# Decoder layer with routed experts: two SBUF regions exchanged, and the first expert weights issued in another order

## The diff under test

The residual rows and the mixture exchange their regions: `x2` now stands in region 1, where slot A's w2 goes, and `mixT` in region 4, where slot B's w2 goes. Slot A's w2 is fetched tile by tile, each after the residual rows under it are stored and normed: tiles 0, 1 and 2 behind the stores of token tiles 3, 5 and 7, tile 3 behind the first w1 tile of slot B. The rest of slot B (w1 tiles 4 to 7, the biases, w2) waits for the index tables, where it waited for the first gather. The sort's semaphores are merged into two, which makes room for the four of the stores.

```diff
-        reg_p, reg_w, reg_kv, reg_h = region(big, 0), region(big, 1), region(big, 3), region(big, 4)
+        reg_p, reg_w, reg_kv, reg_h = region(big, 0), region(big, 4), region(big, 3), region(big, 1)
...
-        x2 = region(big, 4).rearrange("p (t n) -> p t n", t=NT)
-        mixT = region(big, 1).rearrange("p (k n) -> p k n", k=KD)
+        x2 = region(big, 1).rearrange("p (t n) -> p t n", t=NT)
+        mixT = region(big, 4).rearrange("p (k n) -> p k n", k=KD)
...
-        fin = [x2[:, t, :] for t in range(NT)]
+        fin = [region(big, 4)[:, t * D:(t + 1) * D] for t in range(NT)]
...
+            def first_w2(q):
+
+                sp.wait_ge(acc_out[q], 32)
+                sp.wait_ge(rms2_ready, 2 * q + 2)
+                sp.dma_start(w2q[0][q], w2_d[0, q]).then_inc(w2_in[q], 16)
             for t in range(NT):
                 sp.wait_ge(x2_done, 2 * (t + 1))
-                sp.dma_start(acc_d[t * P:(t + 1) * P, :], x2[:, t, :]).then_inc(acc_out, 16)
+                sp.dma_start(acc_d[t * P:(t + 1) * P, :], x2[:, t, :]).then_inc(acc_out[t // 2], 16)
                 sp.wait_ge(xn_ready, t + 1)
                 sp.dma_start(xn_d[t * P:(t + 1) * P, :], xn[t % 2]).then_inc(xn_out[t % 2], 16)
                 if t == 3:
...
                     load_bias(0, bias[0])
+                if t >= 3 and t % 2:
+                    first_w2(t // 2 - 1)
 
             sp.wait_ge(o_proj, 2 * NT)
-            for q in range(W2P):
-                sp.dma_start(w2q[0][q], w2_d[0, q]).then_inc(w2_in[q], 16)
 
             def load_last(k):
                 sp.wait_ge(w1_in[k], 16)
                 sp.dma_start(w1k[1][k], w1_d[NEXP - 1, k]).then_inc(w1_in[k], 16)
-            for k in range(4):
+            load_last(0)
+            first_w2(W2P - 1)
+            for k in range(1, 4):
                 load_last(k)
 
-            sp.wait_ge(xg_in[0], 16)
             for n in range(2):
                 sp.wait_ge(xn_out[n], 16 * NT // 2)
             sp.wait_ge(list_ready, 1)
+            sp.wait_ge(idx_ready, 1)
             for k in range(4, KD):
                 load_last(k)
             sp.wait_ge(bias_in, 16 * NG)
             load_bias(NEXP - 1, bias[1])
-
-            sp.wait_ge(acc_out, 16 * NT)
-            sp.wait_ge(rms2_ready, NT)
-            sp.wait_ge(xn_ready, NT)
             for q in range(W2P):
                 sp.wait_ge(w2_in[q], 16)
                 sp.dma_start(w2q[1][q], w2_d[NEXP - 1, q]).then_inc(w2_in[q], 16)
...
-            pool.wait_ge(acc_out, 16 * NT)
+            for q in range(W2P):
+                pool.wait_ge(acc_out[q], 32)
...
-            dve.tensor_scalar(perm, iota_e[0:32, :], rank_c, None, ALU.is_equal).then_inc(perm_ready, 1)
-            dve.wait_ge(perm_done, 1)
+            dve.tensor_scalar(perm, iota_e[0:32, :], rank_c, None, ALU.is_equal).then_inc(sort_ready, 1)
+            dve.wait_ge(sort_done, 2)
```

More of the change, by code:

```diff
@@ L932, in expert_half @@
         setup, order_in, tab_in, zero_out = sem("setup"), sem("order_in"), sem("tab_in"), sem("zero_out")
-        xn_out, acc_out = [sem("xn_out0"), sem("xn_out1")], sem("acc_out")
+        xn_out, acc_out = [sem("xn_out0"), sem("xn_out1")], [sem(f"acc_out{q}") for q in range(W2P)]
         o_proj, x2_done = sem("o_proj"), sem("x2_done")
@@ L937, in expert_half @@
         rank_done, rank_taken, place_ready, tab_out = (sem(n) for n in ("rank_done", "rank_taken", "place_ready", "tab_out"))
-        count_done, key_ready, key_done, perm_ready, perm_done, nb_ready, end_done, past_ready, blocks_done = (
-            sem(n) for n in ("count_done", "key_ready", "key_done", "perm_ready", "perm_done", "nb_ready", "end_done", "past_ready", "blocks_done"))
+        count_done, sort_ready, sort_done, past_ready, blocks_done = (
+            sem(n) for n in ("count_done", "sort_ready", "sort_done", "past_ready", "blocks_done"))
         time_ready, time_done, event_ready, event_done, rows_ready, list_ready = (
@@ L1282, in _ @@
             dve.drain()
-            dve.tensor_scalar(diag_k, ident[0:32, 0:32], key, None, ALU.mult).then_inc(key_ready, 1)
-            dve.wait_ge(key_done, 1)
+            dve.tensor_scalar(diag_k, ident[0:32, 0:32], key, None, ALU.mult).then_inc(sort_ready, 1)
+            dve.wait_ge(sort_done, 1)
             dve.tensor_scalar(more, bank[3][0:32, 0:32], key, None, ALU.is_gt)
@@ L1288, in _ @@
             dve.drain()
-            dve.tensor_scalar(perm, iota_e[0:32, :], rank_c, None, ALU.is_equal).then_inc(perm_ready, 1)
-            dve.wait_ge(perm_done, 1)
-            dve.tensor_copy(np_e, bank[2][0:32, 8:10]).then_inc(nb_ready, 1)
-            dve.wait_ge(end_done, 1)
+            dve.tensor_scalar(perm, iota_e[0:32, :], rank_c, None, ALU.is_equal).then_inc(sort_ready, 1)
+            dve.wait_ge(sort_done, 2)
+            dve.tensor_copy(np_e, bank[2][0:32, 8:10]).then_inc(sort_ready, 1)
+            dve.wait_ge(sort_done, 3)
             dve.tensor_copy(ends, bank[3][0:32, 64:67])
@@ L1473, in _ @@
             ins.then_inc(count_done, 1)
[L1474 to L1478, removed]
+            pe.wait_ge(sort_ready, 1)
+            pe.matmul(bank[3][0:32, 0:32], ones_f[:, 0:32], diag_k, start=True, stop=True).then_inc(sort_done, 1)
+            pe.wait_ge(sort_ready, 2)
+            pe.matmul(bank[2][0:32, 8:10], perm, nb_e, start=True, stop=True).then_inc(sort_done, 1)
+            pe.wait_ge(sort_ready, 3)
             pe.matmul(bank[3][0:32, 64:65], upto, nb_p, start=True, stop=True)
             pe.matmul(bank[3][:, 65:66], ones_f, nb_p, start=True, stop=True)
-            pe.matmul(bank[3][0:32, 66:67], follow, ex_p, start=True, stop=True).then_inc(end_done, 1)
+            pe.matmul(bank[3][0:32, 66:67], follow, ex_p, start=True, stop=True).then_inc(sort_done, 1)
             pe.wait_ge(past_ready, 1)
```

## The program it belongs to

```python
# h = rms_norm(x); two attention branches ya, yb; gates from h
mixed = sigmoid(ga) * ya + sigmoid(gb) * yb
x = x + mixed @ w_o
# experts, on xn = rms_norm(x)
top_vals, top_idx = lax.top_k(xn @ router_w + router_b, 4)
gates = softmax(top_vals)
# for each token and each of its experts e:
h = xn @ w1[e] + b1[e]            # w1[e]: 1024 x 2048, 8 MB
g, u = split(h); g = min(g, 7); u = clip(u, -7, 7)
act = g * sigmoid(1.702 * g) * (u + 1)
y = act @ w2[e] + b2[e]           # w2[e]: 1024 x 1024, 4 MB
x = x + sum(gates * y)
out = rms_norm(x)
```

## Where the time went without the edit

| what | value |
|---|---|
| median of three runs | 2749.7 us (2749.29 to 2752.17) |
| profiled execution, its own time | 2756.03 us |
| its span in the trace | 2753.8 us |
| TensorE matmul busy | 2501.9 us, 91% |
| mean granted TensorE clock | 0.944 of full speed |
| weight tiles of 1 MB, `big<-in_w` | 396 issues, 14.4 us median to landing |
| scatter into the slot table, 830 to 1240 us | 32 issues, 7.3 us median to landing |
| chain that ended last | PE 50%, DMA 10%, SPq 7% |

### One profiled run, no edit

The page is one execution under the profiler, slowest core; times in us unless marked ns, Lnnn a source line. Parts: engine busy times, 40 slices in busy tenths (PEclk is TensorE's granted clock), DMA queues, the critical chain, the costliest instruction groups (busy, mean ns, idle before and its releaser), DMA issues.

```text
span 2753.8 us, 56739 instructions
## 1 busy us (share of the span) xinstructions
PE 2501.9 (91%) x21774; PEld 1067.0 (39%) x21775; DVE 871.2 (32%) x2217; ACT 361.8 (13%) x919; POOL 509.2 (18%) x643
## 2 busy tenths in 40 slices
PE   8999899999999949879997997997997999989974
PEld 4644455644444513323332342332332333323421
DVE  4431456611012422222332332332332333323323
ACT  2000455410002300000000000000000000000002
POOL 0000000000001222212231222232231332322321
PEclk9999899999999969989998998998998999999987
DMA  4110000230014485999889969669529358374564
GB/s 145 61 46 0 8 9 1 64 113 23 15 67 144 139 300 192 392 398 361 335 326 390 359 222 393 213 215 385 194 55 375 88 197 308 94 274 144 173 246 145
DMA packets 148210, 523.90 MB, mean 190 GB/s; under 512 B 22064, under 2 KB 58576, under 8 KB 114224
## 3 DMA queue, kind: packets, MB, share of 16 engines
q1 hardware_dynamic: 116624, 484.27, 45.9%
q0 software_dynamic: 29280, 38.59, 7.1%
q10 hardware_dynamic: 2256, 0.39, 0.1%
HBM read 491.37 MB, written 32.54 MB: 190 GB/s over the span
## 4 chain that ended last, share of the span: by engine, by line
PE 50%; DMA 10%; SPq 7%; issue 2%; DVE 1%; POOL 0%; ACT 0%; DVEq 0%; ACTq 0%; POOLq 0%
PE xbank L1503 30%; PE xbank L1517 16%; DMA big<-in_w 8%; PE xbank L1455 3%; SPq L1051 3%; SPq L1041 2%; SPq L1046 1%; DMA acc_rows<-big 0%; DMA slot_rows<-big 0%; DVE big L1416 0%; PE xbank L1440 0%; PE xbank L1427 0%; POOL slot_rows L1078 0%; SPq L981 0%; DMA loop_s<-slot_rows,row_i 0%
## 5 line engine op out<-in xcount | busy, mean ns | idle before, releaser
L1503 PE MATMUL xbank<-big,loop_s 128*32 128x512 f32 x9280 | 1089.4, 616 | 145.2 <-DMA big<-in_w 140.0
L1503 PEld LDWEIGHTS xbank<-big,loop_s 128*32 128x32 f32 x9280 | 284.0, 112 | 856.3 <-issue 659.4
L1517 PE MATMUL xbank<-big,loop_s 128*32 128x256 f32 x9280 | 533.9, 382 | 9.9 <-issue 5.3
L1370 DVE TENSOR_TENSOR xbank<-xbank,biases 128x256 f32<-128x256 f32 x145 | 62.7, 432 | 1096.2 <-PE xbank L1517 1096.2
L1517 PEld LDWEIGHTS xbank<-big,loop_s 128*32 128x32 f32 x9280 | 289.4, 111 | 297.5 <-issue 106.3
L1165 ACT ACTIVATE loop_s<-loop_s 128x256 f32<-128x256 f32 x145 | 60.5, 417 | 1588.8 <-DVE loop_s L1382 1588.8
L1098 POOL DMA_INDIRECT acc_rows<-loop_s,idxs x145 | 232.0, 1600 | 122.6 <-POOL idxs L1095 111.5
L607 PE MATMUL pair<-big 128*128 128x512 f32 (+1 forms) x640 | 252.7, 550 | 0.0
L1095 POOL COPY idxs<-idx_all 128x1 int32 x145 | 47.6, 329 | 1019.2 <-ACT loop_s L1171 918.8
L1088 POOL DMA_INDIRECT loop_s<-xn_rows,idxg x148 | 148.1, 1001 | 121.4 <-POOL idxg L1085 109.9
L607 PEld LDWEIGHTS pair<-big 128*128 128x128 f32 x640 | 118.9, 190 | 114.0 <-issue 110.3
(11 more groups left out here) (229 smaller groups left out, 1679.6 us busy)
## 6 DMA issues: line engine op xcount, KB each, us to landing
big<-in_w SPq DMA_DIRECT2D x396, 1024.0 KB, 14.4
biases<-bias_rows SPq DMA_DIRECT2D x132, 96.0 KB
big<-in_x SPq DMA_DIRECT2D x16, 512.0 KB, 4.8
big<-in_w_in SPq DMA_DIRECT2D x4, 2048.0 KB, 7.9
big<-in_w_in SPq DMA_DIRECT2D x16, 512.0 KB, 3.9
big<-in_w_o SPq DMA_DIRECT2D x1, 4096.0 KB, 27.1
acc_rows<-big SPq DMA_DIRECT2D x8, 512.0 KB, 2.6
xn_rows<-big SPq DMA_DIRECT2D x8, 512.0 KB, 4.1
```

Source lines behind the costliest of these rows:

```text
L1503: ins = pe.matmul(up_bank[b][QB * c:QB * c + QB, :].rearrange("p (h k q) -> p h k q", h=2, q=QB), xT[b][:, QB * k:QB * k + QB], w1k[b][k]. ...
L1517: ins = pe.matmul(y_bank[b][QB * j:QB * j + QB, 0:DG], actT[b][:, QB * k:QB * k + QB], w2r[b][:, k, j * DG:(j + 1) * DG], start=(k == 0), ...
```

## Timing with the edit

The edit hardly moved the run time (-0.21%).

| | before | changed |
|---|---|---|
| median, 14 runs each | 2751.2 us (2749.29 to 2755.99) | 2746.15 us (2742.64 to 2751.95) |
| ratio | | 0.9979, 95% interval 0.9971 to 0.9987 |
| profiled execution, its own time | 2756.03 us | 2751.95 us |
| span in the trace | 2753.8 us | 2749.8 us |
| TensorE matmul busy | 2501.9 us | 2508.8 us |

The kernel became 5.05 us faster by the medians, about 0.2%. The code lines have moved: L1014 (w1 of slot B) is now L1019, L1010 (w2 of slot A) L1001, L1503 (up) L1507, L1517 (down) L1521.

A forecast was written before the change was run, and what follows sets the result against it. Where the change acts, transfers and latency, not TensorE, were taken to bound the kernel. 3.7 us (wait) and 3.0 us (slot table read) made 6.7 us: 2749.7 - 6.7 = 2743.0 us, predicted 2743 us, range 2735 to 2750.

The forecast's parts named there:

- The start of the loads: Between routing and the first expert blocks: the saturated stretch of loads starts about 6.7 us earlier.
- waiting for the tables and not for the gather: Second half of slot B starts when the index tables are ready, 995.61, no longer at 999.35: 3.7 us.
- a quicker read of the slot table: With less in the queues, slot table reads fall from 5.7 us towards 2.75 us: 3.0 us gained.
- The last scatter of routing: End of routing: left at 10.6 us; 3 us more if it shortened to the 7.3 us median.
- The gather under load: First gather competes with 4 MB of loads; nothing charged, as TensorE then waits for weights anyway.
- The opposite case of the prediction: Early w2 tiles delay routing's stores and scatters, gather falls behind 4 MB, first blocks free their slot late: about 2756 us; slower 0.09.
- the shift was taken over whole: After the saturated stretch: the landing at 1060.5 us and everything later shift with the loads' start, 6.7 us in all.

## Afterwards

### Why the prediction was right, and where a term was off

**The main cause.** The time follows the moment at which the second half of slot B's weights is issued, because behind it stands a stretch of transfers at about 400 GB/s, some 20 MB long, and TensorE waits at its end. In the trace the change moved that moment from 999.35 to 992.89 us and the fourth block by 4.5 us, the later ones by 2.7 to 7.1 us; the kernel took 2746.15 us instead of 2751.2. With only the start of those loads held back in the changed kernel, until the first gather had landed, it took 2748.89 us; until the second gather had landed, 2750.88 us, ratio 0.9999 (0.9990 to 1.0008): the gain gone with everything else of the change still in place. Beside them the changed kernel took 2746.86 us. Held back by 3.8 and 5.7 us against the index tables (4.49 and 6.41 us after their last copy began, for 0.69 us), the loads cost 2.0 and 4.0 us of median.

**The start of the loads: right.** The prediction had 6.7 us, 3.7 from waiting for the tables and not for the gather, and 3.0 from a quicker read of the slot table; the trace shows 6.46, of which 3.64 are the wait and 2.68 the read. From the last copy into the tables to the loads it is 0.69 us in the three traces of kernels that wait for the tables only, and 4.33 us before. The read took 5.73 us in the kernel before and 5.75 us with the wait alone changed, both with 8 MB of weights in the burst; in the four traces of kernels with two of those megabytes moved ahead it took 3.05, 2.54, 2.60 and 2.46 us. So the early tiles act through this small read, not through their own landing, which nothing waits for.

**The last scatter of routing: right to leave it alone.** The prediction left its 10.6 us unchanged. It took 10.62 and 9.21 us with 8 MB in the burst, and 9.75, 8.58, 9.04 and 10.48 us with 6 MB: scatter, with no gain that can be told. (The prediction spoke of 4 MB beside it; six loads of 1 MB stand in that burst.)

**The gather under load: right to charge nothing, though it slowed.** It took 2.75 us before and 6.45 us after, and the first up product began at 1000.78 where it began at 999.91. But before the end of the stretch TensorE stands for weights in any case, as the timeline of the changed kernel shows (in brackets the idle time of the engine before the instruction, and what ended it):

```profile
1000.78 14.35 PE L1507 MATMUL xbank<-big,loop_s 128*32 128x512 f32 x120 [8.82 <-DVE loop_s L1401]
...
1023.28 1.41 PE L1507 MATMUL xbank<-big,loop_s 128*32 128x512 f32 x8 [3.84 <-DMA big<-in_w]
...
1056.04 1.07 PE L1521 MATMUL xbank<-big,loop_s 128*32 128x256 f32 x16 [1.97 <-DMA big<-in_w]
```

The opposite case of the prediction, stores and scatters of routing delayed by the early tiles, a gather behind the whole 4 MB (10 us) and slow first blocks, did not come. The last scatter was issued at 974.67 and 970.64 us in the two traces of the changed kernel and at 973.94 before. The gather took 6.45 and 6.48 us in them, and in the second of them a weight load issued before it, at 989.39 us, landed 7.4 us later, near 996.8, after the gather, which had landed at 996.36. The Trainium skill, "DMA: Bandwidth & Descriptors", section "Queues, rings and completion order", says that each DMA engine takes turns between its rings, a packet at a time. By that rule a gather on its own queue is stretched but not put behind all that was issued before it; the trace agrees, with 996.36 us for the gather and 996.8 for the earlier load.

**The step that was mis-sized: the shift was taken over whole.** The prediction carried 6.7 us from the start of the loads to the end of the kernel; measured were 5.05 us by the medians. Its 2743.0 us stood on 2749.7 us, the median of three runs; with 14 runs the kernel before took 2751.2 us, so 1.5 of the 3.15 us between 2743.0 and 2746.15 are this base. Its range reached up to 2750 us, where nothing would be gained, so that the time lies within it says little. It took the length of the saturated stretch as fixed. In the trace of before, TensorE's wait behind it ended 61.20 us after the loads were issued, in the changed kernel after 63.15 and 63.16 us: 2 us of the 6.5 went there. In the trace of before, these are TensorE's waits for the last w1 tile and for the last w2 tile of the third expert:

```profile
1044.82 1.94 PE L1503 MATMUL xbank<-big,loop_s 128*32 128x512 f32 x8 [1.41 <-DMA big<-in_w]
...
1060.55 1.07 PE L1517 MATMUL xbank<-big,loop_s 128*32 128x256 f32 x16 [0.26 <-DMA big<-in_w]
```

In the changed kernel the wait for the last w2 tile is the last row of its timeline above, and this is the wait for the last w1 tile:

```profile
1039.16 1.92 PE L1507 MATMUL xbank<-big,loop_s 128*32 128x512 f32 x8 [0.54 <-DMA big<-in_w]
```

So TensorE had stood only 0.26 us for the last load before, and stood 1.97 us for it in the changed kernel. With the first gather's wait put back in the changed kernel the length was 61.48 us, with the wait alone changed 63.02, with the loads held for the second gather 62.98. In that last run both gathers landed before the loads were issued (the second, issued at 996.79, in 2.75 us; the loads at 999.69), so the slowed first gather cannot be all that lengthens the stretch; what does stays open. Nearly half of it is lost before the last w1 tile: TensorE's wait for that tile ended 45.5 and 45.3 us after the issue in the two short stretches and 46.2 to 46.4 us in the four long ones. The DMA views do not show one place: some 46 us in, where by the order of issue the biases are loaded, the rate falls below 350 GB/s for three slices of 1.6 us before and for four in the changed kernel, but for four also with the first gather's wait put back, where the stretch is short.

**What is not settled.** The two parts were timed alone at ratios 0.9990 (0.9981 to 0.9999) for the wait and 0.9995 (0.9986 to 1.0004) for the early tiles, beside 0.9980 for both; the intervals are as wide as the parts. By the medians the wait gave 4.3 us and the early tiles 2.3, beside 4.4 for both; by single traces, counted from the landing of the last routing scatter, 1.8 and 2.8 us, beside 4.4 and 4.9. So how the 5 us divide is not known to better than 2 us. The exchange of regions and the merged semaphores without the early tiles were not tried. Single traces differ by more than the change where it doesn't act: the last routing scatter was issued between 970.64 and 976.91 us in six traces, and later blocks shift by about 2.5 us either way at single waits for an expert's weights. That is why a lone profile of a change of this size proves little, and the waits and durations inside it are to be compared, not its span.

### What to carry to other kernels

Where a saturated stretch of transfers follows a gap in which the queues are nearly empty, look for what its first transfer waits for: here a microsecond there was worth some half a microsecond or more at the end (by the medians 2.0 us for 3.8 and 4.0 for 5.7, each uncertain by 2 to 3 us), even if a small transfer on another queue gets slower by it. A large load that nothing needs yet is best moved away from the small reads on the critical path; here moving 2 MB halved such a read. For effects of 0.2%, change one wait in two doses and see whether the time follows, and count a trace's times from the last point that the change cannot have moved.

### What the runs showed of the hardware

Small transfers stretched to about twice their length beside weight loads from another queue, but did not wait for all of those issued before them: the read of the slot table took 5.73 and 5.75 us beside them and 2.46 to 3.05 us without, the gather of 128 rows 6.45 to 6.52 us and 2.75 to 2.78 us. That the read did not wait shows in the trace of before: it was issued at 986.82 us and landed at 992.55, while a weight load issued at 964.08 landed 29.5 us later, near 993.6. The same sequence of about 20 MB of loads ended in one of two lengths, 61.2 to 61.5 us or 63.0 to 63.2 us, in six traces, which was not expected.
